# Partial sums of the down weights issued in two lanes, and the last two groups of the down product reordered

## The chip, the cores and the metric

The kernel runs on one core of one Trainium2 chip. The metric is the device time of one execution in microseconds (us), from start to end on that core; lower is better. The engines of the core are named as in the profile: PE (TensorE, matrix multiply), DVE (VectorE), ACT (ScalarE), POOL (GpSimd) and SP (SyncE, which here only issues DMAs). All DMAs of the core are carried by the same 16 DMA engines. Those issued by SP go over the queue q1, those issued by POOL over the queue q0.

## The reference

One layer of a streaming encoder on 512 rows of 1024 features, float32, cut here to the data flow:

```python
mod = silu(c) @ w_mod + b_mod                    # 6 x 1024 modulation values
h = rms_norm(x, g_pre_mix) * (1 + sc_m) + sh_m
b_a, c_a, v_a, x_b, g_b, u_a, u_b = split(h @ w_in)          # w_in: 1024 x 7168
y_a = b_a * conv3(c_a * v_a)
y_b = rg_lru(conv4(x_b)) * gelu(g_b)
m = sigmoid(u_a) * (y_a @ w_a_out) + sigmoid(u_b) * (y_b @ w_b_out)
x = x + gt_m * rms_norm(m @ w_o, g_post_mix)
h = rms_norm(x, g_pre_mlp) * (1 + sc_f) + sh_f
y = square(relu(h @ w_mlp_up)) @ w_mlp_down      # 1024 -> 4096 -> 1024
x = x + gt_f * rms_norm(y, g_post_mlp)
```

## The kernel before

Every product is made in float32 accuracy from three matmuls: each operand is split into a high part, rounded by ACT, and a low part, the rest, subtracted by DVE; `mm3` (lines 443 to 447) then issues high x high, low x high and high x low. So each weight chunk of 128 x 1024 values takes this way: SP loads it into one of four slots `raw` (512 KB), ACT writes `w_hi`, DVE writes `w_lo`, and PE reads both in 24 matmuls (a unit). A slot of `w_hi` and `w_lo` is free again when PE is through with the unit four before, so weights can stand ready up to three units ahead.

The order of all work is written out by hand, one program for each engine, tied together by semaphores. The stages follow each other: a mix stage (columns B, C, V, XB of `w_in`, the convolutions and the recurrence), the gate stage (`gate`, 8 rounds of 4 units from about 223 us on, with the columns G, UA, UB of `w_in` and `w_a_out`), the products with `w_b_out` and `w_o`, the up product, and the down product.

In the gate stage SP issues two loads for each unit of PE (`mod_and_next`, lines 613 to 621): 512 KB of `w_mod` into one of two buffers `modraw`, in pieces of 2 KB, and the 512 KB of a later unit into `raw`, in pieces of 512 bytes. The `modraw` load waits until DVE has used up the one two before it (semaphore `mod_acc`). DVE takes the steps of the stage in program order, `modraw` sums (line 1386) between the `w_lo` splits (line 1196), so a late `modraw` also holds back the splits that stand behind it.

The down product is computed from seven half-size products (`D_A11`, `D_A12`, `D_S1` to `D_S4`, `D_A22`); four of them need sums of blocks of `w_mlp_down`. These sums are made long before, in DRAM, by DMA alone: POOL issues, for each of 32 pieces of 512 KB, one DMA that copies a block to its place in `w_dn_sums` (line 731) and one that adds another block onto it (line 733). Both wait on the one semaphore `sums_in` for the DMA before (`sum_piece`), so one POOL DMA is under way at a time. SP waits for the sums in line 682, ahead of the first chunk of each summed product.

The down product runs over 28 groups `a` (7 products of 4 groups), each with two token blocks `tb`, 12 matmuls a block (`down`). In the last product PE ends with group 26 block 0, group 26 block 1, group 27 block 0, group 27 block 1. For each group ACT and DVE make `hd_hi` and `hd_lo` (two slots, `hidden_hi`, `hidden_lo`) and two weight chunks (`down_hi`, `split_lo_down`). Between them stand the steps of the closing norm: sums of squares on ACT (`z_first`, `z_second`), gains and scaled rows on DVE (`z_gain`, `z_rows`), for the four row blocks in the order 2, 3, 0, 1. Row blocks 0 and 1 need the end of the product: block `tb` = 0 gives row block 0, `tb` = 1 gives row block 1.

Of the kernel before, what the change touches and what calls it, by code (L numbers as in the profile page):

```python
# [5 lines left out]
def hybrid_layer_kernel(nc, x, c, w_mod, b_mod, g_pre_mix, g_post_mix, w_in, conv_a_w, conv_a_b,  # L6
# [23 lines left out]
    ALU = mybir.AluOpType  # L30
# [24 lines left out]
    PRODUCTS, SPLITS = 7, 4  # L55
    KHALF = FB // 2
    GROUP = 4
    DGROUPS = KHALF // GROUP
    CHUNKS = 2 * DGROUPS
# [16 lines left out]
    with ctx:  # L76
        def sem(name):
            return ctx.enter_context(nc.semaphore(name))
# [112 lines left out]
        def sums13(n):  # L191
# [69 lines left out]
        modraw_in0 = sem("modraw_in0")  # L261
        modraw_in1 = sem("modraw_in1")
        pool_in0 = sem("pool_in0")
        sums_in = sem("sums_in")
        gbc_in = sem("gbc_in")
        out_done = sem("out_done")
        loads_begun = sem("loads_begun")
# [31 lines left out]
        unit_done = sem("unit_done")  # L299
# [77 lines left out]
        prod_done = sem("prod_done")  # L377
# [15 lines left out]
        xr_in = [xr_in0, xr_in1, xr_in2, xr_in3]  # L393
        rows_in = [rows_in0, rows_in1, rows_in2, rows_in3, rows_in4, rows_in5, rows_in6, rows_in7, rows_in8,
                   rows_in9, rows_in10, rows_in11, rows_in12, rows_in13]
        raw0_in = [raw0_in0, raw0_in1, raw0_in2, raw0_in3, raw0_in4, raw0_in5, raw0_in6, raw0_in7]
        modraw_in = [modraw_in0, modraw_in1]
        up_raw_in = [up_raw_in0, up_raw_in1]
# [39 lines left out]
        def wait(eng, semaphore, count):  # L438

            if not isinstance(count, int) or count > 0:  # L440
                eng.wait_ge(semaphore, count)
# [42 lines left out]
            p, c = divmod(i, CHUNKS)  # L484
            return w_sums[SUMS.index(p), c] if p in SUMS else w_dn_part(*DOWN_PART[p], c)

        def sums_count(n):

            return 32 * n

        def sum_pieces():

# [51 lines left out]
        def _(sp_eng):  # L544
# [134 lines left out]
            for i in range(RAW_SLOTS, CHUNKS * PRODUCTS):  # L679
                p, c = divmod(i, CHUNKS)  # L680
                if p in SUMS and c == 0:
                    sp_eng.wait_ge(sums_in, sums_count(CHUNKS * (SUMS.index(p) + 1)))
                load_chunk(i)
            for i, t in enumerate(Z_ORDER):
                for h in range(2):
# [6 lines left out]
        @block.gpsimd  # L692
        def _(pool):
            nc.gpsimd.memset(ident[:, :], 0.0).then_inc(const_ready, 1)
            pool.wait_ge(const_ready, 1)
            nc.gpsimd.affine_select(out=ident[:, :], in_=ident[:, :], compare_op=ALU.not_equal, fill=1.0,
                                    base=0, pattern=[[-1, P]], channel_multiplier=1).then_inc(const_ready, 1)
            nc.gpsimd.memset(ones[:, :], 1.0).then_inc(const_ready, 1)
            nc.gpsimd.memset(eps_t[:, :], EPS).then_inc(const_ready, 1)

            def first_units_lo(k):
                pool.wait_ge(w0_hi_ready, k + 1)
                nc.gpsimd.tensor_tensor(w0_lo[:, k % W0_RING, :], raw0[:, k, :],
                                        w0_hi[:, k % W0_RING, :].bitcast(f32), ALU.subtract).then_inc(w0_lo_ready, 1)

            def input_lo(k):
                pool.wait_ge(h_hi, k + 1)
                nc.gpsimd.tensor_tensor(ht_lo[:, k, :], xnt[:, k, :], ht_hi[:, k, :].bitcast(f32), ALU.subtract).then_inc(h_lo, 1)


            first_units_lo(0)
            pool.wait_ge(h_lo, 1)
            input_lo(1)
            first_units_lo(1)
            for g in range(1, len(GROUPS)):
                k0, k1 = GROUPS[g]
                first_units_lo(k0)
                input_lo(k0)
                input_lo(k1)
                first_units_lo(k1)  # L720
            pool.wait_ge(mod0_sum, len(GROUPS))
            nc.gpsimd.memset(xbp[:, 0:KB - 1], 0.0).then_inc(const_ready, 1)
            nc.gpsimd.memset(cvp[:, 0:KA - 1], 0.0).then_inc(const_ready, 1)


            pieces = list(sum_pieces())

            def sum_piece(n):
                dst, start, more = pieces[n]
                wait(pool, sums_in, sums_count(n))  # L730
                pool.dma_start(dst, start).then_inc(sums_in, 16)
                pool.wait_ge(sums_in, sums_count(n) + 16)
                pool.dma_start(dst, more, accum_op=ALU.add).then_inc(sums_in, 16)  # L733

            for i in range(4):
                pool.wait_ge(unit_done, 4 * NB // 2 + 4 * i)
                nc.gpsimd.memset(modb[:, i * D:(i + 1) * D], 0.0).then_inc(zeromb_ready, 1)
            pool.wait_ge(zeromb_ready, 4)
            pool.dma_start(modb[0:1, :], b_mod[0:1, 2 * D:6 * D]).then_inc(pool_in0, 16)
            for n in range(len(pieces)):  # L740
                sum_piece(n)


        @block.scalar
        def _(act):
# [406 lines left out]
            for a in range(2, DGROUPS * PRODUCTS):  # L1152
                hidden_hi(a)
                down_hi(2 * a)
                if a == DGROUPS * D_S3:

                    down_copy(d_u2, D_S2, 0)
                down_hi(2 * a + 1)
                if a == DGROUPS * D_S3:
                    down_copy(d_u2, D_S2, 1)  # L1160
                if a == DGROUPS * D_A12 + 2:
                    for tb in range(2):
                        down_copy(d_p1, D_A11, tb)
                    act.wait_ge(gm_ready, 2)
                    A(modb[:, 3 * D + HALF:4 * D], modb[:, 3 * D + HALF:4 * D], ACT.Identity, scale=-1.0).then_inc(gm_ready, 1)
                if a == DGROUPS * D_S2 + 2:
                    for tb in range(2):
                        down_copy(d_p5, D_S1, tb)
                if a == DGROUPS * D_S4 + 2:
                    for t in range(2, TB):  # L1170
                        act.wait_ge(d_summed, summed_count(D_S3, t - 2))
                        z_first(t, 1, d_p5[:, t - 2, :], 2 * (t - 2) + 1)
                if a == D_END + 2:
                    for t in range(2, TB):
                        act.wait_ge(d_summed, summed_count(D_S4, t - 2))
                        z_second(t, 0, d_u2[:, t - 2, :], 4 + t - 1)
                if a == D_END + 3:
                    for t in range(2):
                        act.wait_ge(d_summed, summed_count(D_A12, t))
                        z_first(t, 0, d_p1[:, t, :], 6 + 2 * t + 1)  # L1180
# [7 lines left out]
        def _(dve):  # L1188
# [444 lines left out]
            for a in range(2, DGROUPS * PRODUCTS):  # L1633
                p, g = divmod(a, DGROUPS)
                hidden_lo(a)
                split_lo_down(2 * a)
                split_lo_down(2 * a + 1)
                if p <= D_S2:
                    hidden_sum(p, g)
                if a == DGROUPS * D_S4 + 1:  # L1640
                    for tb in range(2):
                        down_add(d_p5, D_S3, tb)
                if a == DGROUPS * D_S4 + 2:
                    for tb in range(2):
                        down_add(d_p1, D_A12, tb)
                if a == D_END + 1:
                    for tb in range(2):
                        down_add(d_u2, D_S4, tb)
                    dve.wait_ge(gm_ready, 3)
                if a >= D_END + 2:  # L1650
                    t = a - D_END
                    dve.wait_ge(d_summed, summed_count(D_S4, t - 2))
                    z_gain(t, 1, d_p5[:, t - 2, :])
                    z_gain(t, 0, d_u2[:, t - 2, :])
# [12 lines left out]
        def _(pe):  # L1667
# [277 lines left out]
            def down(a, tb, ks):  # L1945

                p, g = divmod(a, DGROUPS)
                for k in ks:
                    i = 2 * a + k // 2
                    if k % 2 == 0:  # L1950
# [7 lines left out]
            DOWN_AFTER = {D_S2: (d_copied, copied_count(D_A11, 0)), D_S3: (d_copied, copied_count(D_S2, 0)),  # L1958
                          D_S4: (d_copied, copied_count(D_S1, 0)), D_A22: (d_summed, summed_count(D_S3, 0))}

            pe.wait_ge(relu_ready, NCONV)
            for a in range(DGROUPS * PRODUCTS):
                p, g = divmod(a, DGROUPS)
                if a == DGROUPS * D_A12:
                    pe.wait_ge(cf2_relu, 2 * NPAIR - 3)
                    pe.wait_ge(c12_ready, NPAIR - 1)
                if a == DGROUPS * D_S1:
                    pe.wait_ge(c11_ready, NPAIR - 1)
                    pe.wait_ge(cf2_relu, 2 * NPAIR - 1)
                pe.wait_ge(hd_lo_ready, a + 1)  # L1970
                for tb in range(2):
                    if g == 0 and p in DOWN_AFTER:
                        semaphore, count = DOWN_AFTER[p]
                        pe.wait_ge(semaphore, count + tb)
                    if tb == 0:
                        mm = down(a, tb, range(GROUP))
                        if g == DGROUPS - 1:
                            mm.then_inc(prod_done, 1)
                    else:
                        down(a, tb, range(GROUP // 2)).then_inc(unit_done, 1)  # L1980
                        down(a, tb, range(GROUP // 2, GROUP)).then_inc(unit_done, 1)


_INS = ['x', 'c', 'w_mod', 'b_mod', 'g_pre_mix', 'g_post_mix', 'w_in', 'conv_a_w', 'conv_a_b',
# [23 lines left out]
```

## Time and profile before

| what | value |
|---|---|
| median of 3 runs | 806.25 us (804.32 to 807.34) |
| the profiled execution | 807.34 us |
| its span, first to last instruction | 805.7 us |
| mean granted clock of PE | 0.993 |
| busy: PE, DVE, ACT, POOL | 794.7, 565.8, 476.6, 81.6 us |

A profile shows one execution. Its busy times tell how full an engine is, not what ends last; for that one reads the waits of the engine that is full, and the stretches in which its suppliers have little room. In the rows further down, a DMA queue's share is the time that its packets took, as a share of the time of all 16 DMA engines; 100% over all queues is a full set of engines.

### The profile page before, as it was taken

To read this page: it belongs to the slowest core of one execution; us is meant where nothing else is said; L and a number is where in the kernel's file an instruction comes from. 1 tells how busy PE (TensorE), PEld (TensorE's weight loads), DVE (VectorE), ACT (ScalarE), POOL (GpSimd) and SP (SyncE) were. 2 spreads that over 40 slices of the span, in tenths; PEclk is the share of its full clock that TensorE was granted. 3 is DMA by queue.
4 is the path that set the end of the run, shared out by engine and by line. 5 is a ranking of instruction groups with operands and counts; after the bars stand their busy time and mean duration, and the time that the engine had idled before them with its cause. 6 is when DMAs were issued, how large, how long until landed. Compare 5 with 4: busy or idle time off the path is not lost.

```text
span 805.7 us, 12177 instructions
## 1 busy us (share of the span) xinstructions
PE 794.7 (99%) x4196; PEld 686.9 (85%) x4196; DVE 565.8 (70%) x714; ACT 476.6 (59%) x682; POOL 81.6 (10%) x94
## 2 busy tenths in 40 slices
PE   8999999999999999999999999999999999999996
PEld 8888788888888888888888789999999988888885
DVE  4776666666677556555586569877777598887778
ACT  6467777766665434444233566766666666555654
POOL 1550000001111111111011111111110000000000
PEclk9999999999999999999999999999999999999999
DMA  9961433327589999999978866777777395655502
GB/s 307 348 181 42 111 111 111 111 85 196 140 225 309 286 241 288 250 287 250 252 196 214 237 136 145 184 160 204 184 187 185 127 372 185 204 191 182 202 1 104
DMA packets 150949, 155.73 MB, mean 193 GB/s; under 512 B 5868, under 2 KB 118660, under 8 KB 150660
## 3 DMA queue, kind: packets, MB, share of 16 engines
q1 hardware_dynamic: 139300, 121.71, 48.9%
q0 software_dynamic: 11552, 33.57, 19.5%
q8 instruction: 20, 0.33, 0.2%
q14 instruction: 13, 0.11, 0.0%
q10 hardware_dynamic: 64, 0.02, 0.0%
HBM read 153.18 MB, written 35.65 MB: 234 GB/s over the span
## 4 chain that ended last, share of the span: by engine, by line
PE 90%; DVE 4%; DMA 2%; ACT 1%; issue 1%; SPq 1%; DVEq 0%; ACTq 0%
PE ps L445 30%; PE ps L447 29%; PE ps L446 29%; DMA mod_raw<-in_w_mod_dram 1%; DMA raw<-in_w_o_dram 1%; DMA graw<-in_w_gate_i_dram 1%; DVE xs L1630 1%; PE ps L1704 0%; DVE y L1620 0%; PE ps L1848 0%; DVE sp L1220 0%; PE ps L1683 0%; SPq L570 0%; DVE w_lo L1288 0%; DVE w_lo L1569 0%
## 5 line engine op out<-in xcount | busy, mean ns | idle before, releaser
L445 PE MATMUL ps<-ht_hi,w_hi 128*128 128x512 f32 x448 | 175.7, 392 | 0.0
L446 PE MATMUL ps<-ht_lo,w_hi 128*128 128x512 f32 x448 | 174.7, 390 | 0.0
L447 PE MATMUL ps<-ht_hi,w_lo 128*128 128x512 f32 x448 | 174.6, 390 | 0.0
L1196 DVE TENSOR_TENSOR w_lo<-raw,w_hi 128x1024 fp32r<-128x1024 f32 x68 | 82.9, 1224 | 51.7 <-ACT w_hi L755 50.8
L445 PEld LDWEIGHTS ps<-ht_hi,w_hi 128*128 128x128 f32 x448 | 84.4, 188 | 18.7 <-issue 1.0
L447 PEld LDWEIGHTS ps<-ht_hi,w_lo 128*128 128x128 f32 x448 | 84.2, 188 | 17.7
L446 PEld LDWEIGHTS ps<-ht_lo,w_hi 128*128 128x128 f32 x448 | 84.4, 188 | 17.4
L755 ACT ACTIVATE w_hi<-raw 128x1024 fp32r<-128x1024 f32 x68 | 71.1, 1051 | 35.4 <-PE ps L447 24.5
L445 PE MATMUL ps<-w_hi,hd_hi 128*128 128x512 f32 x224 | 87.3, 390 | 0.0
L447 PE MATMUL ps<-w_hi,hd_lo 128*128 128x512 f32 x224 | 87.2, 389 | 0.0
L446 PE MATMUL ps<-w_lo,hd_hi 128*128 128x512 f32 x224 | 87.1, 389 | 0.0
L445 PE MATMUL ps<-tx_hi,wop_hi 128*128 128x256 f32 x224 | 63.4, 283 | 0.0
L446 PE MATMUL ps<-tx_lo,wop_hi 128*128 128x256 f32 x224 | 63.4, 283 | 0.0
L447 PE MATMUL ps<-tx_hi,wop_lo 128*128 128x256 f32 x224 | 63.4, 283 | 0.0
L1054 ACT ACTIVATE hd_hi<-hid 128x1024 fp32r<-128x1024 f32 x28 | 29.7, 1060 | 54.1 <-PE ps L447 54.1
L1574 DVE TENSOR_TENSOR hd_lo<-hid,hd_hi 128x1024 fp32r<-128x1024 f32 x28 | 34.3, 1225 | 26.9 <-ACT hd_hi L1054 26.9
L445 PEld LDWEIGHTS ps<-w_hi,hd_hi 128*128 128x128 f32 x224 | 42.0, 188 | 9.1 <-DVE w_lo L1569 0.2
L1386 DVE SCALAR_TENSOR_TENSOR modb<-modraw,c_act,modb 128x512 f32 (+1 forms) x64 | 47.9, 749 | 2.5 <-DMA modraw<-in_w_mod_dram 1.4
L446 PEld LDWEIGHTS ps<-w_lo,hd_hi 128*128 128x128 f32 x224 | 42.0, 188 | 8.7
L447 PEld LDWEIGHTS ps<-w_hi,hd_lo 128*128 128x128 f32 x224 | 42.0, 188 | 8.6
L733 POOL DMA_DIRECT2D w_dn_sums<-in_w_mlp_down_dram x32 | 33.3, 1040 | 156.7 <-DMA w_dn_sums<-in_w_mlp_down_dram 80.5
L445 PE MATMUL ps<-h_hi,wop_hi 128*128 128x256 f32 x168 | 47.5, 283 | 0.0
(255 smaller groups left out, 1717.3 us busy)
## 6 DMA issues: line engine op xcount, KB each, us to landing
raw<-in_w_in_dram SPq DMA_DIRECT2D x48, 512.0 KB, 5.6
w_dn_sums<-in_w_mlp_down_dram POOLq DMA_DIRECT2D x48, 512.0 KB, 6.7
modraw<-in_w_mod_dram SPq DMA_DIRECT2D x32, 512.0 KB, 5.9
up_raw<-in_w_mlp_up_dram SPq DMA_DIRECT2D x56, 256.0 KB, 5.2
raw_y<-w_dn_sums SPq DMA_DIRECT2D x24, 512.0 KB, 4.2
mod_raw<-in_w_mod_dram SPq DMA_DIRECT2D x32, 256.0 KB, 7.5
w_dn_sums<-w_dn_sums POOLq DMA_DIRECT2D x16, 512.0 KB, 4.7
raw<-in_w_mlp_down_dram SPq DMA_DIRECT2D x12, 512.0 KB, 4.9
```

The source lines that it names most:

```text
L445: nc.tensor.matmul(dst, l_hi, r_hi, start=first, stop=False, skip_group_check=chained)
L446: nc.tensor.matmul(dst, l_hi, r_lo, start=False, stop=False, skip_group_check=chained)
L447: return nc.tensor.matmul(dst, l_lo, r_hi, start=False, stop=last, skip_group_check=chained)
L733: pool.dma_start(dst, more, accum_op=ALU.add).then_inc(sums_in, 16)
L755: A(w_hi[:, slot, :], raw[:, slot, :], ACT.Copy).then_inc(w_hi_ready, 1)
L1054: A(hd_hi[:, a % 2, :, :], hid_part(upper, late, g), ACT.Copy).then_inc(hd_hi_ready, 1)
L1196: V.tensor_tensor(w_lo[:, slot, :], raw[:, slot, :], f(w_hi[:, slot, :]), ALU.subtract).then_inc(w_lo_ready, 1)
L1386: V.scalar_tensor_tensor(modb[:, ds(n * HALF, HALF)], modraw[:, j % 2, a, :], c_act[:, 2 * j + a:2 * j + a + 1], modb[:, ds(n * HALF, HALF ...
L1574: V.tensor_tensor(hd_lo[:, a % 2, :, :], hid_part(*HD_PART[p], g), f(hd_hi[:, a % 2, :, :]), ALU.subtract).then_inc(hd_lo_ready, 1)
L1630: V.scalar_tensor_tensor(xs[:, t, cs], y2[:, t % 2, cs], stat[:, t:t + 1], xs[:, t, cs], ALU.mult, ALU.add).then_inc(z_out, 1)
```

## The change

Two things change. First, POOL's sums. The 32 pieces are handed out by turns to two lanes, each with a semaphore of its own (`pool_in0`, which the load of `b_mod` used already, and `pool_in1`). POOL issues the copies of two pieces, each after its lane's last add, and then the two adds, each after its lane's copy. SP's wait for the sums is now one on each lane. The bytes moved are the same.

```diff
-            for n in range(len(pieces)):
-                sum_piece(n)
+            pieces = list(sum_pieces())
+            for n in range(len(pieces) // 2):
+                for l in range(2):
+                    dst, start, _ = pieces[2 * n + l]
+                    pool.wait_ge(pool_in[l], lane_count(l, n, 1))
+                    pool.dma_start(dst, start).then_inc(pool_in[l], 16)
+                for l in range(2):
+                    dst, _, more = pieces[2 * n + l]
+                    pool.wait_ge(pool_in[l], lane_count(l, n + 1, 0))
+                    pool.dma_start(dst, more, accum_op=ALU.add).then_inc(pool_in[l], 16)
...
-                    sp_eng.wait_ge(sums_in, sums_count(CHUNKS * (SUMS.index(p) + 1)))
+                    for l in range(2):
+                        sp_eng.wait_ge(pool_in[l], lane_count(l, (SUMS.index(p) + 1) * CHUNKS // 2, 1))
```

Second, the end of the down product. PE takes block 0 of groups 26 and 27 first, then block 1 of both, so that block 0 is complete 24 matmuls before the end instead of 12. The norm steps of row blocks 2 and 3 on ACT and DVE, and the first half of those of blocks 0 and 1 on ACT, move one group earlier.

```diff
-                if a == D_END + 2:
+                if a == D_END + 1:
...
-                if a == D_END + 3:
+                if a == D_END + 2:
...
-                if a >= D_END + 2:
-                    t = a - D_END
+                if D_END + 1 <= a < D_END + 3:
+                    t = a - D_END + 1
...
-            for a in range(DGROUPS * PRODUCTS):
+            for a in range(D_END + DGROUPS - 2):
...
+                    down_block(a, tb)
+            for tb in range(2):
+                for a in range(D_END + DGROUPS - 2, D_END + DGROUPS):
                     if tb == 0:
...
+                        pe.wait_ge(hd_lo_ready, a + 1)
+                    down_block(a, tb)
```

On POOL, the last memory clears, the load of `b_mod` and the first sums before (256x1x512 is a block of 256 rows of 2 KB):

```order
L737 MEMSET modb 128x1024 [waits unit_done] x4
L739 DMA modb<-in_b_mod_dram 1x16x256 [waits zeromb_ready]
L731 DMA w_dn_sums<-in_w_mlp_down_dram 256x1x512
L733 DMA w_dn_sums<-in_w_mlp_down_dram 256x1x512 [waits sums_in]
L731 DMA w_dn_sums<-in_w_mlp_down_dram 256x1x512 [waits sums_in]
```

Each DMA waits for the one ahead of it. The same place now:

```order
L730 MEMSET modb 128x1024 [waits unit_done] x4
L732 DMA modb<-in_b_mod_dram 1x16x256 [waits zeromb_ready]
L739 DMA w_dn_sums<-in_w_mlp_down_dram 256x1x512 [waits pool_in0]
L739 DMA w_dn_sums<-in_w_mlp_down_dram 256x1x512 [waits pool_in1]
L743 DMA w_dn_sums<-in_w_mlp_down_dram 256x1x512 [waits pool_in0]
L743 DMA w_dn_sums<-in_w_mlp_down_dram 256x1x512 [waits pool_in1]
```

Two copies now stand in a row, then two adds, and each waits only for the DMA two places ahead.

On ACT, from the weight chunks of group 25 to those of group 27, before (`d_u` and `d_p` are the sums whose squares are taken):

```order
L1062 ACTIVATE w_hi<-raw 128x1024 [waits raw_in3,unit_done]
L1054 ACTIVATE hd_hi<-hid 128x1024 [waits tx_f32,unit_done]
L1062 ACTIVATE w_hi<-raw_y 128x1024 [waits rows_in0,unit_done]
L1062 ACTIVATE w_hi<-raw_y 128x1024 [waits rows_in1,unit_done]
L1137 ACTIVATE junk_148,zsum<-d_u_145 128x512 [waits d_summed]
L1149 ACTIVATE stat<-zsum 128x1 [waits y_sq]
L1137 ACTIVATE junk_148,zsum<-d_u_145 128x512 [waits d_summed]
L1149 ACTIVATE stat<-zsum 128x1 [waits y_sq]
L1054 ACTIVATE hd_hi<-hid 128x1024 [waits tx_f32,unit_done]
L1062 ACTIVATE w_hi<-raw_y 128x1024 [waits rows_in2,unit_done]
```

The same stretch now:

```order
L1064 ACTIVATE w_hi<-raw 128x1024 [waits raw_in3,unit_done]
L1139 ACTIVATE junk_148,zsum<-d_u_145 128x512 [waits d_summed]
L1151 ACTIVATE stat<-zsum 128x1 [waits y_sq]
L1139 ACTIVATE junk_148,zsum<-d_u_145 128x512 [waits d_summed]
L1151 ACTIVATE stat<-zsum 128x1 [waits y_sq]
L1056 ACTIVATE hd_hi<-hid 128x1024 [waits tx_f32,unit_done]
L1064 ACTIVATE w_hi<-raw_y 128x1024 [waits rows_in0,unit_done]
L1064 ACTIVATE w_hi<-raw_y 128x1024 [waits rows_in1,unit_done]
L1139 ACTIVATE junk_148,zsum<-d_p_144 128x512 [waits d_summed]
L1145 ACTIVATE zsum<-zsum,eps_t 128x1 [waits y_sq]
L1139 ACTIVATE junk_148,zsum<-d_p_144 128x512 [waits d_summed]
L1145 ACTIVATE zsum<-zsum,eps_t 128x1 [waits y_sq]
```

The squares of `d_u` moved ahead of `hd_hi` of group 26, and those of the first halves of row blocks 0 and 1 (`d_p_144`) ahead of `hd_hi` of group 27, where they stood behind its chunks before.

## Rows read from the trace of the kernel before

**Rows 1.** The page, busy us (share of the span) and instructions; tenths in 40 slices.

```profile
PE 794.7 (99%) x4196; PEld 686.9 (85%) x4196; DVE 565.8 (70%) x714; ACT 476.6 (59%) x682; POOL 81.6 (10%) x94
...
DMA  9961433327589999999978866777777395655502
```

**Rows 2.** What PE waited for: us in total, times, longest us.

```profile
PE ps L1679 <- DMA crows<-in_c_dram: 2.3, 1, 2.3
PE ps L445 <- DVE w_lo L1419: 1.2, 1, 1.2
```

**Rows 3.** DMA queues, 224 to 388 us: packets, MB, share of 16 engines.

```profile
q1 hardware_dynamic: 40567, 32.07, 64.8%
q0 software_dynamic: 4151, 12.03, 33.5%
```

**Rows 4.** The instructions of the tile w_dn_sums: duration ns, first and last start.

```profile
L733 POOL DMA_DIRECT2D w_dn_sums<-in_w_mlp_down_dram x32: 1025/1040/1076, 196.2 to 612.7; - x32
L667 SPq DMA_DIRECT2D raw_y<-w_dn_sums x24: 319/319/339, 656.4 to 739.5; - x24
```

**Rows 5.** DMA queues as in rows 3, 275 to 277 us.

```profile
q1 hardware_dynamic: 691, 0.67, 99.4%
q0 software_dynamic: 8, 0.01, 2.3%
```

**Rows 6.** DMA queues as in rows 3, 272.5 to 274.5 us.

```profile
q0 software_dynamic: 163, 0.32, 87.2%
q1 hardware_dynamic: 185, 0.09, 22.2%
```

**Rows 7.** DMA queues as in rows 3, 241 to 244 us.

```profile
q0 software_dynamic: 232, 0.45, 82.5%
q1 hardware_dynamic: 286, 0.30, 30.2%
```

**Rows 8.** The page, DMA queues over the whole span.

```profile
q0 software_dynamic: 11552, 33.57, 19.5%
```

**Rows 9.** Timeline of POOL: start us, us, instruction, idle before it and releaser.

```profile
190.25 0.73 POOL L731 DMA_DIRECT2D w_dn_sums<-in_w_mlp_down_dram  x1
...
608.05 0.52 POOL L731 DMA_DIRECT2D w_dn_sums<-w_dn_sums  x1 [7.70 <-DMA w_dn_sums<-in_w_mlp_down_dram]
```

**Rows 10.** DMA queue of SP, 100 to 190 us, in the columns of rows 3.

```profile
q1 hardware_dynamic: 18668, 9.35, 36.4%
```

**Rows 11.** Timeline, 262 to 292 us: a split on DVE and the matmul that reads it.

```profile
274.35 1.23 DVE L1196 TENSOR_TENSOR w_lo<-raw,w_hi 128x1024 fp32r<-128x1024 f32 x1 [0.52 <-ACT w_hi L755]
...
289.75 0.39 PE L445 MATMUL ps<-ya_hi,w_hi 128*128 128x512 f32 x1
```

**Rows 12.** Timeline of DVE, ACT near the end, in the columns of rows 9.

```profile
782.42 1.28 DVE L1616 TENSOR_TENSOR d_u<-d_u,ps 128x512 f32<-128x512 f32 x2
783.36 1.06 ACT L1054 ACTIVATE hd_hi<-hid 128x1024 fp32r<-128x1024 f32 x1 [2.48 <-PE ps L447]
...
787.16 0.62 ACT L1137 ACTIVATE junk<-d_u 128x512 f32<-128x512 f32 x1
...
788.80 1.06 ACT L1054 ACTIVATE hd_hi<-hid 128x1024 fp32r<-128x1024 f32 x1 [0.60 <-PE ps L447]
...
789.89 1.23 DVE L1574 TENSOR_TENSOR hd_lo<-hid,hd_hi 128x1024 fp32r<-128x1024 f32 x1 [0.67 <-ACT hd_hi L1054]
791.03 2.35 DVE L1569 TENSOR_TENSOR w_lo<-raw_y,w_hi 128x1024 fp32r<-128x1024 f32 x2
...
799.68 0.60 ACT L1137 ACTIVATE junk<-ps 128x512 f32<-128x512 f32 x1 [1.70 <-PE ps L447]
800.17 0.20 ACT L1137 ACTIVATION_READ_ACCUMULATOR junk<-ps 128x1 f32 x1
...
800.88 0.68 DVE L1620 TENSOR_TENSOR y<-ps,modb 128x512 f32<-128x512 f32 x1
```

**Rows 13.** Busy us of PE, PEld, DVE, ACT, POOL, then PEclk, DMA share, GB/s.

```profile
799.00:805.70 6.70, 0.64 (x3) 0.19 (x1) 4.02 (x8) 0.98 (x3) 0.00 (x0) 0.72 0.44 170
```

More of the change, by code:

```diff
@@ L263, in hybrid_layer_kernel @@
         pool_in0 = sem("pool_in0")
-        sums_in = sem("sums_in")
+        pool_in1 = sem("pool_in1")
         gbc_in = sem("gbc_in")
@@ L395, in hybrid_layer_kernel @@
                    rows_in9, rows_in10, rows_in11, rows_in12, rows_in13]
+        pool_in = [pool_in0, pool_in1]
         raw0_in = [raw0_in0, raw0_in1, raw0_in2, raw0_in3, raw0_in4, raw0_in5, raw0_in6, raw0_in7]
@@ L485, in chunk_rows, with lane_count @@
             return w_sums[SUMS.index(p), c] if p in SUMS else w_dn_part(*DOWN_PART[p], c)
-        def sums_count(n):
-            return 32 * n
+        def lane_count(l, n, step):
+            return 16 * (2 * n - 1 + step + (l == 0))
         def sum_pieces():
@@ L723, in _ @@
             nc.gpsimd.memset(cvp[:, 0:KA - 1], 0.0).then_inc(const_ready, 1)
[L726 to L733, printed above, removed]
             for i in range(4):
@@ L1959, in _, with down_block @@
                           D_S4: (d_copied, copied_count(D_S1, 0)), D_A22: (d_summed, summed_count(D_S3, 0))}
+            def down_block(a, tb):
+                p, g = divmod(a, DGROUPS)
+                if g == 0 and p in DOWN_AFTER:
+                    semaphore, count = DOWN_AFTER[p]
+                    pe.wait_ge(semaphore, count + tb)
+                if tb == 0:
+                    mm = down(a, tb, range(GROUP))
+                    if g == DGROUPS - 1:
+                        mm.then_inc(prod_done, 1)
+                else:
+                    down(a, tb, range(GROUP // 2)).then_inc(unit_done, 1)
+                    down(a, tb, range(GROUP // 2, GROUP)).then_inc(unit_done, 1)
             pe.wait_ge(relu_ready, NCONV)
-            for a in range(DGROUPS * PRODUCTS):
-                p, g = divmod(a, DGROUPS)
+            for a in range(D_END + DGROUPS - 2):
                 if a == DGROUPS * D_A12:
@@ L1971, in _ @@
                 for tb in range(2):
-                    if g == 0 and p in DOWN_AFTER:
-                        semaphore, count = DOWN_AFTER[p]
-                        pe.wait_ge(semaphore, count + tb)
+                    down_block(a, tb)
+            for tb in range(2):
+                for a in range(D_END + DGROUPS - 2, D_END + DGROUPS):
                     if tb == 0:
[L1976 to L1981, printed above, removed]
+                        pe.wait_ge(hd_lo_ready, a + 1)
+                    down_block(a, tb)
 _INS = ['x', 'c', 'w_mod', 'b_mod', 'g_pre_mix', 'g_post_mix', 'w_in', 'conv_a_w', 'conv_a_b',
```

## Prediction

> **What bounds the kernel now.** The page's first part shows PE busy for 794.7 us, 99% of the span of 805.7 [rows 1]. The view of PE's waits comes next: its largest wait after the first load is 1.2 us, once [rows 2]. So PE sets the time, nothing that feeds it is late, and a change away from PE can save next to nothing. The question to ask of such a change is how near to late it brings one of PE's suppliers. The DMA line in 40 slices shows where that could be: full from the twelfth slice to the twentieth, which is the gate stage [rows 1].
>
> The gate stage in numbers. Between 224 and 388 us SP's queue moved 32.07 MB in 64.8% of the 16 engines' time, and POOL's queue took a further 33.5% [rows 3]. That is 98% together, with PE never waiting. PE's pace sets what SP's queue has to bring: 32.07 MB / 164 us = 0.196 MB per us.
>
> **The sums in two lanes: what could be gained.** POOL's last add is issued at 612.7 us, and SP reads the first sum at 656.4 [rows 4], held there by its own program and not by the sums. Earlier sums are of no use to anyone, so the gain is zero. The same 64 DMAs are issued by POOL, which has nothing else to do then, so the issues cost nothing either. What is left is the load on the DMA engines.
>
> **What a POOL DMA does to SP's loads.** Three short windows show it. From 275 to 277 us SP's queue had the engines alone: 99.4% and 0.67 MB, which is 0.335 MB per us [rows 5]. From 272.5 to 274.5 us a POOL add was under way while SP loaded rows of 512 bytes: POOL's queue took 87.2% of the time, SP's 22.2%, with 163 packets against 185, and 0.32 MB against 0.09 [rows 6]. The engines gave turns by the packet, and POOL's packets are four times as large. SP was left 0.045 MB per us. From 241 to 244 us SP had 2 KB rows of `w_mod` as well, and got 0.30 MB in 3 us, 0.10 per us, against POOL's 82.5% [rows 7].
>
> The Trainium skill has this as a rule (DMA: Bandwidth & Descriptors, section on queues, rings and completion order): each engine goes round the queues that have work, packet by packet. If the turns went by bytes instead, SP would keep about 0.17 MB per us beside POOL, and with the empty times worked out below its queue would get 0.21, enough to hide the change; by packets it isn't. The packet counts of rows 6 bear the rule out.
>
> One unit of PE in the gate stage needs 0.524 MB in 512-byte rows and 0.524 MB in 2 KB rows. Beside POOL that takes 0.524/0.045 + 0.524/0.10 = 11.7 + 5.2 = 16.9 us, or 0.062 MB per us; alone, 0.335. With e as the share of time in which POOL's queue is empty, SP's queue gets 0.062 (1 - e) + 0.335 e.
>
> **How empty POOL's queue is.** Over the span its packets took 19.5% of 805.7 us, 157 us [rows 8], 4.9 us a piece. While active it holds about 85% of the engines [rows 6, 7], so a piece keeps it active for 5.8 us. A piece lasts (608.05 - 190.25)/31 = 13.5 us [rows 9], so the queue is empty for 7.7 us of them, 3.85 us for each DMA: landing, wait, issue, first packet. In the gate stage e is 1 - 33.5/85 = 0.61 and SP's queue could get 0.062 x 0.39 + 0.335 x 0.61 = 0.229 MB per us against 0.196 needed. That fits a PE that doesn't wait, with 15% in hand.
>
> With two lanes the 3.85 us of one lane pass while the other lane's DMA is active. A pair of pieces keeps the queue active for 11.6 us. If the two DMAs of a pair go through the queue one behind the other, the second copy (an estimate of 2.1 us, 5.8 less 3.7 for the add) covers part of the first one's 3.85, and an add covers nearly all: 1.9 us stay empty in a pair. I take 4, since the 16 engines don't end together. Then a pair lasts 15.6 us, e = 0.26, all 32 pieces are done at 190 + 16 x 15.6 = 440 us, and SP's queue gets 0.062 x 0.74 + 0.335 x 0.26 = 0.133 MB per us, 68% of what PE's pace needs.
>
> **What that costs.** The mix stage before it needs only 9.35 MB / 90 us = 0.104 [rows 10] and stays whole. From the stage's start at 223.5 us to 440 us, SP's queue falls behind by 216.5 x 0.32 = 69 us of PE's work. PE feels this after its store of ready weights is used up: a split that ends at 275.6 us is read from 289.75 us on [rows 11], 14.2 us. The way from queue to PE is short: `modraw` late, DVE stuck in front of it, the `w_lo` splits behind it late. So 69 - 14 = 55 us. Bounds: with only 1.9 us empty, e = 0.14, 0.100 MB per us or 51%, done at 406 us, and the loss is 182.5 x 0.49 - 14 = 75. If the two DMAs of a pair share the queue by turns and land together, nothing of the 3.85 is covered: 19.3 us a pair, e = 0.40, 0.171 or 87%, and the 164 us of the gate stage take 188.5, a loss of 10 us. I take 55, since a copy takes POOL 0.73 us to issue [rows 9], so the two stand in their queue one behind the other.
>
> By the fixed cost of about 2 us for each POOL-issued DMA that the Trainium skill gives (DMA: Bandwidth & Descriptors, on the anatomy of one DMA), two lanes would leave no empty time, SP's queue would get 0.062, and an estimate of the loss is (376 - 223.5) x 0.68 - 14 = 90 us. The trace has 3.85 us in its place.
>
> **The end.** The gain first: block 0 is done 12 matmuls earlier, so DVE is free when block 1 ends. Now the last gain on DVE starts at 800.88, while ACT's squares, begun at 799.68, are through at 800.4 [rows 12]. That returns some 0.45 us. Against it, ACT has the squares of `d_u` ahead of `hd_hi` of group 26. Their sum on DVE ends at 783.7, the second square with its root takes 1.0 us, so `hd_hi` starts near 784.9 where it was 783.36; its two chunks and the two squares that moved up (1.0 and 1.0 us each) put `hd_hi` of group 27 at 789.9 where it was 788.80. The first chunk of `w_lo` of group 27 was ready at 792.2 (791.03 and half of 2.35); it moves by the same 1.1 us to 793.3. PE now wants it 12 matmuls after group 26 begins at 788.8, at 791.5 instead of 794.2. PE waits 1.8 us, and 2.4 if DVE's gains, also moved up, come in between. The second chunk, 1.2 us later, is in time for its 1.36. I put 2.0 - 0.45 = +1.5 us, with -0.5 and +2.5 as bounds. This end is small against what a measurement can tell, 0.5% or 4 us.
>
> **The sum.** The profiled execution took 807.34 us, 1.1 over the median of 806.25. 807.34 + 55 + 1.5 = 863.8, and against the median 862.8: **863 us**.
>
> **The rivals.** *Partial cover* (18%): the pair lands together, or the lanes cover less for another reason; 806 + 10 + 1.5 = 818, and between 810 and 835 in general. [rows 9] never has two sums in flight, so nothing excludes it. *Hidden anyway, not slower* (24%): POOL's queue stays as empty as now, since the second DMA of a pair doesn't start before the first has landed, or SP's packets get more turns when its queue is long. It decides at e = 0.49, where SP's queue gets the 0.196 that PE needs; then only the end counts, 807.8 (805.7 to 808.8). For it speaks that rows 6 and 7 are short stretches, of 2 and 3 us, taken for the price of a whole stage. Against it, that the present e of 0.61 is not far above 0.49. *Faster* (3%): the end works without the wait, and the one wait of 1.2 us on a split of `w_o` [rows 2], which has POOL's traffic beside it, is gone: 806.25 - 0.5 - 1.2 = 804.6, inside 0.5%; more than that needs a cause that no row shows. *Worse than 890* (5%): in the 6.7 us in which PE had nearly stopped its mean granted clock was 0.72 [rows 13], part of it at the lower level of 1.2 GHz; were that level kept through a stage full of pauses, a unit would take 10.9 us instead of 5.45, longer than the 5.45/0.68 = 8.0 of the loads, so PE sets a worse pace: 216.5/2 - 14 = 94, or 902 us.
>
> **How the numbers follow.** The forecast case (loads at 51% to 75% of need, 835 to 890 us) has 50%, and the four rivals 18, 24, 3 and 5. Slower by over 0.5% is 50 + 18 + 5 = 73%, within 24%, faster 3%. For 8 in 10 the range takes the forecast case, the partial cover, and the upper half of the hidden case, so 806 to 890; the rest, 5 + 3 + 12, is left out.
>
> **What would show it.** Right: POOL's copies start in pairs, the last add is near 440 us instead of 612.7; in the gate stage POOL's queue has far more than 33.5% of the engines and SP's less than 64.8; DVE waits for `modraw` and PE for `w_lo`, together 50 to 60 us, and none of it after POOL is done; `modraw` takes much longer than now to land. Wrong: PE without waits there although the sums end early, which would say that SP's loads keep their share, or sums that end near 600 us, which would say that two DMAs of one queue don't cover each other. At the end, a wait of PE of about 2 us in group 27 for `w_lo` or `hd_lo`, and the last gain about 0.75 us behind the last matmul.

## The result, and the profile after

| | median us | range | ratio to before, 95% interval |
|---|---|---|---|
| before | 805.9 | 804.32 to 807.34 | |
| after | 827.85 | 824.96 to 834.65 | 1.0285 (1.0218 to 1.0353) |
| after, in a second comparison | 824.68 | 823.86 to 827.37 | 1.023 (1.0209 to 1.0252) |

The change costs 19 to 22 us. The forecast was 57 us, with 806 to 890 us as the range. The profiled execution of the changed kernel took 823.69 us, span 822.0, so its trace tells of a loss of 16.3 us of span, somewhat less than the medians. In the gate stage a line of the changed kernel has a number that is 2 higher than before (L1821 is now L1823).

The page after (lines as in [rows 1] and [rows 8]):

```profile
PE 798.3 (97%) x4196; PEld 687.4 (84%) x4196; DVE 564.9 (69%) x714; ACT 477.4 (58%) x682; POOL 82.1 (10%) x94
...
DMA  9961433329999999999997703233333396655502
...
q0 software_dynamic: 11552, 33.57, 17.0%
```

The DMA engines are now full for longer, until the sums end soon after 440 us, and nearly idle for a slice from about 473 us on. PE's largest waits after (beside [rows 2]):

```profile
PE ps L1822 <- DVE modb_lo L1379: 11.6, 5, 4.2
PE ps L1681 <- DMA crows<-in_c_dram: 3.3, 1, 3.3
PE ps L446 <- DVE w_lo L1571: 1.7, 1, 1.7
```

Two new waits: 11.6 us in the gate stage and 1.7 us at the end. The first is not on a weight split, as forecast, but on `modb_lo`, the last step of the chain of `modraw` sums, which PE reads in `mod_columns` (L1822). The queues from 224 to 388 us (beside [rows 3]):

```profile
q1 hardware_dynamic: 35057, 28.16, 55.1%
q0 software_dynamic: 7415, 21.32, 52.1%
```

SP's queue brought 28.16 MB / 164 us = 0.172 MB per us, 88% of the 0.196 of before. POOL's queue rose from 33.5% to 52.1%. The POOL instructions (beside [rows 4] and [rows 9]), first the tile's view, then the timeline:

```profile
L743 POOL DMA_DIRECT2D w_dn_sums<-in_w_mlp_down_dram x32: 1040/1052/1073, 200.6 to 439.1; - x32
```

```profile
193.48 1.38 POOL L739 DMA_DIRECT2D w_dn_sums<-in_w_mlp_down_dram  x2 [3.62 <-DMA modb<-in_b_mod_dram]
200.62 1.07 POOL L743 DMA_DIRECT2D w_dn_sums<-in_w_mlp_down_dram  x1 [5.76 <-DMA w_dn_sums<-in_w_mlp_down_dram]
201.91 1.04 POOL L743 DMA_DIRECT2D w_dn_sums<-in_w_mlp_down_dram  x1 [0.22 <-issue]
...
439.07 1.04 POOL L743 DMA_DIRECT2D w_dn_sums<-in_w_mlp_down_dram  x1 [2.35 <-DMA w_dn_sums<-w_dn_sums]
```

The copies start in a pair, and the last add is issued at 439.07 us (forecast 440). Where the stage loses time, in the columns of [rows 13]; the first two lines are of after, and the fence behind them has the same stretches before:

```profile
224.00:388.00 164.00, 156.59 (x680) 128.16 (x679) 92.07 (x113) 69.56 (x84) 33.74 (x41) 0.99 1.07 302
240.00:260.00 20.00, 16.31 (x65) 13.01 (x65) 10.62 (x14) 7.98 (x9) 4.87 (x6) 0.91 1.09 324
```

```profile
224.00:388.00 164.00, 164.00 (x724) 135.53 (x723) 104.58 (x128) 76.25 (x93) 18.44 (x23) 1.00 0.98 269
240.00:260.00 20.00, 20.00 (x89) 16.52 (x88) 14.30 (x18) 11.46 (x14) 1.71 (x2) 1.00 1.09 302
```

In 20 us around the first pause PE did 65 matmuls in place of 89. The whole of it can be read at one pair of lines, the last matmul of `mod_columns`, which ends the chain of `w_mod`. Timeline of PE before, and then after:

```profile
395.85 0.39 PE L1821 MATMUL ps<-modb_lo,ones 128*128 128x512 f32 x1
```

```profile
410.34 0.40 PE L1823 MATMUL ps<-modb_lo,ones 128*128 128x512 f32 x1
```

It is 14.5 us late, and the 1.7 us at the end make most of the rest of the 16.3. Between the two the delay stays: PE begins the `w_o` product 16.1 us late (450.3 for 434.2 us), no longer waits there for the 1.2 us of [rows 2], and begins the down product 14.7 us late (661.7 for 647.0 us).

### The profile page after: what moved, and what is told of

The parts are those of the page before. It is cut to its first block, busy times and chain, and to the rows that moved or that the text cites. A ratio compares the mean times of both kernels' runs of the same rounds, so it can differ in the third digit from the quotient of the medians.

```text
span 822.0 us, 12177 instructions
## 1 busy us (share of the span) xinstructions
PE 798.3 (97%) x4196; PEld 687.4 (84%) x4196; DVE 564.9 (69%) x714; ACT 477.4 (58%) x682; POOL 82.1 (10%) x94
## 4 chain that ended last, share of the span: by engine, by line
PE 64%; DMA 22%; DVE 6%; ACT 3%; issue 2%; SPq 1%; DVEq 0%; ACTq 0%; POOL 0%
PE ps L446 21%; PE ps L447 21%; PE ps L448 21%; DMA raw<-in_w_in_dram 9%; DMA w_dn_sums<-in_w_mlp_down_dram 4%; DMA raw<-in_w_b_out_dram 3%; DMA modraw<-in_w_mod_dram 3%; DVE modb L1388 2%; DMA raw<-in_w_a_out_dram 2%; ACT w_hi L757 1%; DMA mod_raw<-in_w_mod_dram 1%; DVE w_lo L1198 1%; DMA graw<-in_w_gate_i_dram 1%; DMA erows<-in_b_mod_dram 1%; SPq L620 0%
## 5 line engine op out<-in xcount | busy, mean ns | idle before, releaser
L447 PE MATMUL ps<-h_lo,wop_hi 128*128 128x256 f32 x168 | 47.5, 283 | 0.0
```

Of the source, the lines that this page charges most:

```text
L447: nc.tensor.matmul(dst, l_hi, r_lo, start=False, stop=False, skip_group_check=chained)
```

## The experiments

All are variants of the two kernels, and each cut of code shows the lines that matter. "Lanes alone" is the changed kernel with the end of before, and is the base where nothing else is said.

**1. Each half of the change alone.** `e1_lanes_only` has POOL's loop of the change, and PE, ACT and DVE end as before (cut against the changed kernel):

```diff
-            for a in range(D_END + DGROUPS - 2):
+            for a in range(DGROUPS * PRODUCTS):
```

> The sums in two lanes alone, the end as before. If the lanes carry the whole loss (theory: POOL's queue is busier in the gate stage and SP's loads come late), this is slower than before by as much as the changed kernel was, 2.0 to 3.3%, or 822 to 833 us, with PE waiting for modb_lo in the gate stage. If the reordered end shares in the loss by more than the 1.5 us forecast, this run is 5 us or more below the changed kernel, at 815 to 821 us.

`e2_end_only` keeps the serial sums and has the new end (cut against the changed kernel):

```diff
-            for n in range(len(pieces) // 2):
-                for l in range(2):
...
+            for n in range(len(pieces)):
+                sum_piece(n)
```

> The reordered end alone, the sums one at a time as before. Forecast of the prediction: +1.5 us (-0.5 to +2.5), so 805 to 809 us, within 0.5% of before; PE waits once near the end for w_lo of group 27, 1.7 to 2.4 us, and the last gain on DVE follows the last square of ACT without DVE being busy. The rival, that the end costs a share of the 22 us, gives 811 us or more.

Lanes alone: 821.78 us, ratio 1.0197 (1.0175 to 1.0218), +15.5 us. New end alone: 807.8, ratio 1.0026 (1.0015 to 1.0037), +1.6 us against the forecast 1.5. PE's wait in the latter is the one that was named:

```profile
PE ps L445 <- DVE w_lo L1569: 1.7, 1, 1.7
```

Together that is 17.1 us, where the whole change gave 22. So the change ran again:

> The changed kernel once more, beside the one below and many runs of the kernel before, since the lanes alone gave +15.5 us and the new end alone +1.6, 17.1 together, while the whole change gave +22. Theory of two independent parts: 823 us (820 to 826). If the parts make each other worse: 827 or more again.

It took 824.68 us, +18.5. The two ratios of the parts make 1.0197 x 1.0026 = 1.0224, inside this run's interval of 1.0209 to 1.0252, and so the parts are taken as adding up.

**2. Which piece of the end costs.** `e8_pe_order_only` is the kernel before with PE's new order only; the norm steps on ACT and DVE stay where they were.

```diff
-            for a in range(DGROUPS * PRODUCTS):
...
+            for a in range(D_END + DGROUPS - 2):
...
+            for tb in range(2):
+                for a in range(D_END + DGROUPS - 2, D_END + DGROUPS):
```

> One part of the end alone: PE's new order of the last two groups, with ACT's and DVE's norm steps where they were before and the sums one at a time. By the working of the prediction PE waits 0.7 us for w_lo of group 27 instead of 1.7 to 2.4, and the last gain comes 0.45 us sooner after the last square: 805.5 to 807 us, 1 to 2 us below e2. If e2's 1.6 us come from PE's order itself, this is as slow as e2: 807.5 to 808.5 us.

806.11 us, ratio 1.0 (0.9987 to 1.0013), and PE's wait for the split of group 27 fell to this:

```profile
PE ps L445 <- DVE w_lo L1569: 0.9, 1, 0.9
```

So PE's new order by itself costs nothing that can be measured. The 1.6 us come with the norm steps that were moved one group earlier; that it is those ahead of `hd_hi` is the prediction's working, and no run moved them alone.

**3. Is it the overlap with SP's loads?** `e3_lanes_late` holds the lanes back until the gate stage is over:

```diff
             pieces = list(sum_pieces())
+            pool.wait_ge(unit_done, U_BOUT)
```

> As e1, but POOL begins the sums only when the gate stage is over (unit_done at U_BOUT, near 388 us), still in two lanes. If the loss is contention with SP's loads in the gate stage, it goes: 804 to 809 us, with the last sum issued near 640 us. If it comes from the lanes as such (more DMAs in flight, their load on POOL or on memory at any time), it stays at 820 us or more. A loss of 3 to 10 us would say that the products with w_b_out and w_o, and the loads of x and w_up near 440 us, have little room as well.

810.46 us, ratio 1.0052 (1.0037 to 1.0068). PE's waits have none left in the gate stage, and the last matmul of `mod_columns` starts at 395.25 us, where it was 395.85 us before. So the loss of the gate stage is gone as a whole. What this run loses shows as a new wait in the up product, where the sums now run:

```profile
PE ps L446 <- ACT u_sb L1101: 4.4, 3, 1.7
```

On balance 11 of the 15.5 us come back, since the sums cost 4.2 us in their new place. `e9_half_in_gates` lets only the first eight of 16 pairs run there:

```diff
             for n in range(len(pieces) // 2):
+                if n == 8:
+                    pool.wait_ge(unit_done, U_BOUT)
```

> Two lanes as in e1, but POOL makes 16 of the 32 pieces at once and the other 16 only after the gate stage. By the pace of e1 (15.6 us a pair) the first half ends near 315 us, so SP's loads fall behind for 92 us of the gate stage instead of all of it, at 0.17 MB per us against 0.196: 12 us of PE's work. If PE first uses up a store of ready weights, 14 us, as the prediction had it, nothing is lost: 805 to 809 us. If there is no such store and PE feels the lag at once, at modb_lo, the loss is 8 to 12 us: 814 to 818 us.

815.18 us, ratio 1.0111 (1.0082 to 1.0139), +8.3, with one pause in PE already at 254 us:

```profile
PE ps L1824 <- DVE modb_lo L1381: 3.9, 1, 3.9
```

Half the traffic costs half the time; the last matmul of `mod_columns` is 6.7 us late here, at 402.51 us. A store of 14 us ahead of PE should have hidden nearly all of this one, and didn't.

**4. Is it turns by the packet?** `e5_wide_rows` loads the same bytes of `w_in` and `w_a_out` in rows of 4 KB in place of 512 bytes, so SP's queue needs fewer packets:

```diff
-                    load_unit(U_GATE + 4 * n + 4 + j, j, view[:, :, ds(col + nxt * P, P)])
+                    load_unit(U_GATE + 4 * n + 4 + j, j, view[:, j, 0:D])
```

> The sums in two lanes as in e1, but the unit loads of the gate stage bring as many bytes in rows of 4 KB instead of 512 bytes (other weights than the layer's, so this part of the computation is changed). If the DMA engines give turns by the packet, SP now moves eight times the bytes of each turn beside POOL, its loads land early, and the gate stage costs nothing: 804 to 810 us. If the engines are simply full, since SP and POOL together ask for more bytes than they move, the bytes are the same and the loss stays near that of e1, 818 to 826 us.

811.84 us, ratio 1.0082 (1.0053 to 1.0112), +6.0. That lies between the two expectations and meets neither. The profile is of the quickest execution (805.8 us) and has no wait of PE in the gate stage; the other four took 811.64 to 814.05 us, and where they lose their time is not shown. The queues, 224 to 388 us, with 4 KB rows and then in the lanes alone:

```profile
q1 hardware_dynamic: 13240, 31.85, 52.9%
q0 software_dynamic: 7215, 20.57, 51.1%
```

```profile
q1 hardware_dynamic: 34297, 27.62, 53.4%
q0 software_dynamic: 7368, 21.15, 53.2%
```

Both queues take about the same time in the two runs, but SP's packets carry 31.85 MB and not 27.62. So wide rows do two things at once: they change what SP gets in a turn, and they need less engine time for a byte. Counted packet by packet in the two traces, while POOL had nine or more packets in flight, SP's queue moved 0.114 MB per us with wide rows and held 4.6 engines, against 0.067 and 3.5. The share of the engines and the bytes for that share both grew, each by some 30%. `e6_big_packets` changes the other side and has a plain copy of a contiguous block where each add was, which goes in packets of 32 KB:

```diff
-                    dst, _, more = pieces[2 * n + l]
+                    dst = pieces[2 * n + l][0]
+                    more = w_mlp_down[0, (2 * n + l) * P:(2 * n + l + 1) * P, :].rearrange("p (k n) -> p k n", k=2)
...
-                    pool.dma_start(dst, more, accum_op=ALU.add).then_inc(pool_in[l], 16)
+                    pool.dma_start(dst, more).then_inc(pool_in[l], 16)
```

> Two lanes as in e1, but each add is a plain copy of 512 KB that lies in one piece, which goes as 16 packets of 32 KB (the sums are then no sums, so this part is left out). Still 64 DMAs of the same bytes. In e1's records SP's queue gets about 0.075 MB per us in 512-byte rows beside a POOL add and 0.13 beside a copy in 32 KB packets. If the price comes from the adds with their many 2 KB packets, the loss falls to a third or less: 806 to 813 us, with the last POOL DMA well before 400 us. If any POOL transfer in flight costs alike, the loss stays above 12 us: 818 us or more.

805.96 us, ratio 0.9996 (0.9982 to 1.001). The queues, 224 to 388 us:

```profile
q1 hardware_dynamic: 40046, 31.81, 62.5%
q0 software_dynamic: 2715, 26.09, 40.8%
```

POOL moved more bytes in this stretch than in the lanes alone (26.09 against 21.15 MB), and SP still got nearly all it needed. Bytes in flight are not the cost. What costs, by these rows, is the engine time that POOL's queue takes: 53.2% for 21.15 MB with the adds, 2.5% for each MB, and 40.8% for 26.09 MB with the copies, 1.6% for each. The last of these DMAs was issued at 397.0 us, later than expected.

The Trainium skill (DMA: Bandwidth & Descriptors, on queues, rings and completion order) has the engine going round its queues packet by packet. The two runs fit that and don't prove it. With turns alone a packet of 32 KB would be the worse neighbour, as it took 1.3 us against 0.2 for one of 2 KB; that the loss went all the same speaks for the engine time. How much of the gain of wide rows is owed to turns stays open.

**5. Is it the order of steps?** `e4_modlo_first` makes `modb_lo` before the split that stands ahead of it on DVE, and its high part likewise on ACT:

```diff
+                after_g()
                 split_lo(U_GATE + 4 * n + 4, 0)
-                after_g()
```

> As e1, but in the gate stage ACT makes modb_hi before the w_hi split that waits for the unit load, and DVE makes modb_lo before the matching w_lo split. The loads are as late as in e1. If PE loses its time at the matmul of the modulation rows, whose modb_lo stands behind a split held up by its load, the waits for modb_lo go and the time falls to 808 to 816 us. If PE loses it through the store of ready weights, as the prediction had it, nothing changes: 822 to 833 us, with the waits moved to w_lo.

`e7_raw_first` lets SP issue the load of the weight chunk before its wait for a free `modraw`:

```diff
+                    load_unit(U_GATE + 4 * n + 4 + j, j, view[:, :, ds(col + nxt * P, P)])
...
-                    load_unit(U_GATE + 4 * n + 4 + j, j, view[:, :, ds(col + nxt * P, P)])
```

> As e1, but SP issues the load of the unit weights ahead of the load of w_mod in each step of the gate stage, so that it no longer stands behind the wait for DVE's modulation sums. The bytes are the same. If the loss is a round trip (DVE sum, load issued, landing, split, next DVE sum, three units long, at most 16.3 us for a landing of 12.5), this loop is opened and the time falls to 808 to 815 us. If SP's queue simply moves too few bytes beside POOL, the time stays at 819 to 828 us.

825.61 us (1.0232, 1.0215 to 1.025) and 823.66 us (1.0214, 1.0188 to 1.024): neither helps. In the first the wait for `modb_lo` stayed, and one for `yb_lo` came with it, none for `w_lo`:

```profile
PE ps L1821 <- DVE modb_lo L1378: 10.2, 5, 3.8
PE ps L446 <- DVE yb_lo L1400: 4.2, 1, 4.2
```

The rate at which SP's queue is served sets the loss. Which consumer is late first doesn't.

**6. How the loss grows with the fill of POOL's queue.** `e10_four_lanes` hands the pieces to four lanes:

```diff
-            for n in range(len(pieces) // 2):
-                for l in range(2):
+            for n in range(len(pieces) // 4):
+                for l in range(4):
```

> Four lanes, so up to four POOL DMAs in flight. POOL's queue should be empty for next to no time. If the prediction's price beside POOL is right (0.062 MB per us for SP) and two lanes cost less only since the queue was still empty for 39% of the time, SP now falls to 0.06 to 0.10 MB per us while the sums run, they end near 360 to 380 us, and the loss is 50 to 80 us: 855 to 885 us. If SP's queue keeps about 0.10 MB or more beside POOL in any case, or two lanes had filled the queue already, the loss stays near e1's or rises little: 820 to 840 us.

886.65 us, ratio 1.0983 (1.0954 to 1.1011), +80 us, just above the 855 to 885 that were expected. The queues, 224 to 388 us and then 224 to 360 us, in which the sums run throughout; PE's waits; and the whole stretch in the columns of [rows 13]:

```profile
q0 software_dynamic: 9404, 27.68, 69.8%
q1 hardware_dynamic: 21046, 16.80, 36.1%
```

```profile
q0 software_dynamic: 8844, 26.62, 79.9%
q1 hardware_dynamic: 12867, 10.40, 27.4%
```

```profile
PE ps L1824 <- DVE modb_lo L1381: 51.2, 3, 24.7
PE ps L448 <- DVE w_lo L1200: 16.0, 4, 7.6
```

```profile
224.00:388.00 164.00, 96.84 (x366) 76.77 (x365) 54.98 (x67) 40.76 (x49) 41.69 (x51) 0.78 1.06 272
```

`e12_staggered_lanes` goes the other way. Two lanes again, but POOL issues the add of piece k and right behind it the copy of piece k + 1:

```diff
+            lane_copy(0)
+            for k in range(len(pieces)):
+                n, l = divmod(k, 2)
+                dst, _, more = pieces[k]
+                pool.wait_ge(pool_in[l], lane_count(l, n + 1, 0))
+                pool.dma_start(dst, more, accum_op=ALU.add).then_inc(pool_in[l], 16)
+                if k + 1 < len(pieces):
+                    lane_copy(k + 1)
```

> The lanes alone, end as before, with the same 64 DMAs in another order: the add of piece k, then the copy of piece k + 1, each after its lane's last DMA, so that an add and a copy are in flight together instead of two copies and then two adds. Theory that the pairs move in step and leave POOL's queue empty at both of their turns: staggered DMAs cover each other better, the last add comes earlier than 439 us (near 400), POOL's queue takes 60% or more of 224 to 388 us, and the time is 835 to 850 us. Rival, that the empty time of the queue doesn't depend on the order of two DMAs in flight: last add near 440, 52%, and 822 us like the lanes in pairs.

811.25 us, ratio 1.0058 (1.0034 to 1.0082). Both expectations missed: this order, too, has two DMAs in flight, and leaves POOL's queue emptier than the pairs do. The last add is at 506.9 us. The queues, 224 to 388 us, and the timeline of POOL:

```profile
q1 hardware_dynamic: 40448, 32.01, 63.0%
q0 software_dynamic: 5879, 17.18, 43.3%
```

```profile
295.50 1.04 POOL L746 DMA_DIRECT2D w_dn_sums<-in_w_mlp_down_dram  x1 [8.33 <-DMA w_dn_sums<-w_dn_sums]
296.07 0.97 POOL L739 DMA_DIRECT2D w_dn_sums<-w_dn_sums  x1
305.32 1.03 POOL L746 DMA_DIRECT2D w_dn_sums<-in_w_mlp_down_dram  x1 [8.28 <-DMA w_dn_sums<-w_dn_sums]
305.89 0.97 POOL L739 DMA_DIRECT2D w_dn_sums<-w_dn_sums  x1
```

Two more stretches of it, 294 to 299 us and 299.5 to 303 us:

```profile
q1 hardware_dynamic: 2222, 1.70, 108.4%
q0 software_dynamic: 6, 0.00, 0.3%
```

```profile
q0 software_dynamic: 266, 0.97, 107.3%
q1 hardware_dynamic: 133, 0.16, 14.0%
```

A cycle lasts 9.8 us. The two DMAs issued together are active together, for some 5 us, and for the other 5 the queue holds next to nothing (0.3% above) while they land and the next two are issued. Nothing covers that time, because nothing is left in the queue.

## Why the prediction was wrong in size and right in kind

**What bounds the kernel, and what can be gained: right.** Sums that are ready 174 us earlier bring nothing. SP reads the first at 671.1 us, still by its own program.

**What a POOL DMA does to SP's queue: right as a sum.** The prediction's two prices, 0.062 MB per us beside POOL and 0.335 alone, can be tried on each run: the share of POOL's queue over 85% is taken as its active time, the rest is e. The last two columns are counted packet by packet in the same traces: the share of the stretch in which no packet of POOL's queue was in flight, and what SP's queue moved in the rest of it. "Lanes alone" is an execution of 828.18 us, the slowest of its five.

| 224 to 388 us | POOL's queue | e | rate by the two prices | measured | no POOL packet | rate in the rest |
|---|---|---|---|---|---|---|
| before | 33.5% | 0.61 | 0.229 | 0.196 | 44% | 0.120 |
| staggered lanes | 43.3% | 0.49 | 0.196 | 0.195 | 39% | 0.117 |
| after | 52.1% | 0.39 | 0.168 | 0.172 | 24% | 0.115 |
| lanes alone | 53.2% | 0.37 | 0.164 | 0.168 | 14% | 0.139 |
| four lanes | 69.8% | 0.18 | 0.111 | 0.102 | 13% | 0.076 |
| four lanes, to 360 us | 79.9% | 0.06 | 0.078 | 0.076 | 1% | 0.074 |

Once POOL's measured share is put in, the sum holds within a tenth over the whole stage. The first two rows test it from one side only, as PE takes no more than 0.196. The point from which the change decides, e = 0.49, is borne out: the staggered lanes stand on it, PE hardly waits in their profile (808.46 us), and their median is 5 us up.

**The step that failed: that SP gets 0.062 whenever POOL's queue isn't empty.** The prediction read from two short windows that POOL's queue holds 85% of the engines while active, and put "I take 4, since the 16 engines don't end together", so a pair of 15.6 us and e = 0.26. The length is right: (439.07 - 201.91)/15 = 15.8 us. The queue was not emptier than that either: it had no packet in 24% of the stage, 3.8 us of a pair (17% in the second trace of the change, 14% in the lanes alone). What was wrong is the rest of the pair. There POOL's packets held 52.1/76 = 69% of the engines and not 85%, and SP's loads moved 0.115 MB per us and not 0.062: 0.76 x 0.115 + 0.24 x 0.35 = 0.172, with 0.35 as SP's rate while POOL's queue was empty. The two windows lie in the thick of a transfer. Over the stage before, POOL's queue had only one to eight packets in flight for 25% of the time, with the other engines free for SP, which moved 0.22 MB per us there. The same two errors, e = 0.61 where 44% was empty and 0.062 where 0.120 was moved, nearly made up for each other in the kernel before, so the check against PE's pace couldn't show them. Carried over to two lanes with a new e alone, they no longer did. Said in engine time, the prediction gave POOL's queue 9.8/15.6 = 63% in the stage, and it took 52.1%: the packets of a piece took 17.0% x 822.0 / 32 = 4.37 us and not 4.9.

The number is that of the rival *partial cover* (0.171 MB per us, 87%), which had 18%. Its first mechanism, a pair that lands together, isn't what happened. Timeline of POOL, after:

```profile
252.38 0.53 POOL L739 DMA_DIRECT2D w_dn_sums<-w_dn_sums  x1 [3.32 <-DMA w_dn_sums<-in_w_mlp_down_dram]
257.45 0.51 POOL L739 DMA_DIRECT2D w_dn_sums<-w_dn_sums  x1 [4.54 <-DMA w_dn_sums<-in_w_mlp_down_dram]
258.88 1.06 POOL L743 DMA_DIRECT2D w_dn_sums<-in_w_mlp_down_dram  x1 [0.92 <-DMA w_dn_sums<-w_dn_sums]
264.10 1.04 POOL L743 DMA_DIRECT2D w_dn_sums<-in_w_mlp_down_dram  x1 [4.16 <-DMA w_dn_sums<-w_dn_sums]
```

The lanes run some 5 us out of step, so one's landing does lie beside the other's transfer, much as the forecast case had it.

**What it costs: two more terms mis-sized, against each other.** The rival put a loss of 24.5 us in the loads, less a store of 14, so 10; the lanes cost 15.5 us. The store was read from a `w_lo` split, but PE is first late for `modb_lo`, and that has less in hand. In the trace of before, DVE and PE:

```profile
245.17 0.68 DVE L1377 TENSOR_TENSOR modb_lo<-modb,modb_hi 128x512 f32 x1
...
250.68 0.39 PE L1820 MATMUL ps<-modb_hi,ones 128*128 128x512 f32 x1
```

It is ready at 245.85 and read at 250.68, 4.8 us. In the changed kernel it comes 8.1 us later, and PE stands still:

```profile
252.14 1.23 DVE L1198 TENSOR_TENSOR w_lo<-raw,w_hi 128x1024 fp32r<-128x1024 f32 x1 [3.53 <-ACT w_hi L757]
253.28 0.68 DVE L1379 TENSOR_TENSOR modb_lo<-modb,modb_hi 128x512 f32 x1
...
254.10 0.79 PE L1822 MATMUL ps<-modb_hi,ones 128*128 128x512 f32 x1 [3.69 <-DVE modb_lo L1379]
```

And the forecast let the lag grow until the sums end at 440 us, 216.5 us long. PE's last need of this chain is over at 410 us, 186.5 us after the stage's start, and from there on PE waits for nothing of it. With the measured rate: 186.5 x 0.12 = 22 us behind in the loads, less the 4.8 us in hand, 17; the trace has 14.5, the lanes alone 15.5, and the difference is not traced. The way of the delay was right in kind (`modraw` and `raw` late, DVE held in program order), but its first victim was not the splits.

**The end: right.** 1.7 us of waiting where 1.8 was worked out, +1.6 us in all against +1.5.

**The rivals.** *Hidden anyway* is out: POOL's share rose from the 33.5% of [rows 3] to 52.1%. *Worse than 890* needs the lower clock, which did appear: 0.91 from 240 to 260 us, but 0.99 over the stage. With four lanes, where PE stood for up to 24.7 us, it was 0.78.

What stays open: why the packets of a piece took 4.37 us and not 4.9 with two POOL DMAs in flight. The shares of both queues add up to 107% after and to 98% before, so part of it may be how their time is counted. Nor is the wait for `u_sb` in the up product, 4.4 us with the lanes held back, traced to its cause; it appeared with POOL's traffic there.

## What to carry to other kernels

Before more DMAs are put in flight on a queue, ask who needs the engines meanwhile and who gains from an earlier end. Here no one did, and the idle time between serial DMAs was what let the loads keep up. A background transfer has a price for each us in which it is under way, and the kernel has a threshold: the rate the foreground needs, which can be worked out before. Take that price over whole cycles of the transfer, with its beginnings and ends, and not from its densest us. Over the gate stage of the kernel before it was 0.120 MB per us and not 0.062 (or more, as SP's queue had pauses of its own there), and with it the prediction's own sum gives 0.74 x 0.120 + 0.26 x 0.335 = 0.176 where 0.172 was measured. A check on the kernel before can pass with two errors that cancel, and so can a right end time. And read the time in hand on each path into the busy engine, not on one of them; the shortest counts.

## What the runs showed of the hardware that was not expected

Two DMAs issued 0.6 us apart on POOL's queue were active in one stretch and left it empty, or nearly so, for some 5 us of 9.8. Where they stood in pairs of one kind (after) the lanes ran out of step and a piece took 7.9 us, against 9.8 staggered and 13.5 one at a time.

TensorE ran slower right after a pause. PE after, behind the pause of 3.69 us at 254.10 us, two stretches in the columns of [rows 13]:

```profile
254.00:257.00 3.00, 2.90 (x7) 2.33 (x8) 1.38 (x2) 0.72 (x2) 0.00 (x0) 0.50 1.32 393
257.00:260.00 3.00, 3.00 (x14) 2.41 (x13) 2.09 (x3) 1.40 (x2) 1.57 (x2) 0.96 0.84 259
```

The granted clock was 0.50 in the first stretch, the level of 1.2 GHz, and matmuls came 0.43 us apart (255.11, 255.54); then it was 0.96 and they came 0.24 apart (257.48, 257.72). So a pause cost PE more than its own length: 11.6 us of waits went with 14.5 us of delay.
